# A hybrid decoder step on eight cores: V scratch by pair of heads, w_out cast in DRAM, earlier K quarters, V stores from ScalarE

**Trace summary.** One profiled execution on the slowest core, in us unless ns is written; L12 is line 12 of the kernel. 1 busy time (PEld: TensorE's weight loads), 2 busy tenths in 40 slices (PEclk: granted clock), 3 DMA queues, 4 the chain that ended last, 5 costly groups with the idle time before them and its releaser, 6 DMA issues.

```text
span 1146.3 us, 19473 instructions; the slowest of 8 cores (1133.6 to 1146.3 us)
## 1 busy us (share of the span) xinstructions
PE 1006.5 (88%) x6320; PEld 544.8 (48%) x6320; DVE 532.5 (46%) x909; ACT 453.4 (40%) x791; POOL 235.1 (21%) x248
## 2 busy tenths in 40 slices
PE   1679998999997899797999979699986988989996
PEld 1344444555443344343664446466664655634442
DVE  2565213556664360377216655436552553524333
ACT  2343223545444223444112235565663665621111
POOL 1133102222343470223104411121120111100000
PEclk9989999999998899999999979999997988999998
DMA  9986024566774369500974925999998899434431
GB/s 218 209 184 128 35 94 117 138 165 157 178 197 112 105 121 215 121 1 12 169 126 59 114 38 79 133 149 159 136 150 129 136 162 141 79 114 162 162 133 60
DMA packets 167841, 146.13 MB, mean 127 GB/s; under 512 B 88112, under 2 KB 150832, under 8 KB 162320
## 3 DMA queue, kind: packets, MB, share of 16 engines
q0 software_dynamic: 73936, 55.67, 36.4%
q1 hardware_dynamic: 93808, 89.21, 31.8%
HBM read 165.44 MB, written 34.93 MB: 175 GB/s over the span
## 4 chain that ended last, share of the span: by engine, by line
PE 66%; DMA 15%; DVE 7%; ACT 5%; issue 5%; POOL 1%; SPq 0%; DVEq 0%; ACTq 0%; POOLq 0%
PE ps L643 32%; PE ps L786 11%; DMA arena<-kscr 6%; PE ps L730 6%; DMA arena<-w_in 5%; PE ps L641 5%; PE ps L698 4%; PE ps L717 4%; DMA v_own<-arena 2%; PE ps L627 1%; PE ps L653 1%; ACT arena L884 1%; DMA arena<-b_s 1%; DVE arena L991 1%; DVE arena L1000 1%
## 5 line engine op out<-in xcount | busy, mean ns | idle before, releaser
L643 PE MATMUL ps<-arena 128*128 128x512 bf16 (+1 forms) x2176 | 497.5, 386 | 35.7 <-DMA arena<-w_in 10.4
L643 PEld LDWEIGHTS ps<-arena 128*128 128x128 bf16 (+1 forms) x2176 | 210.4, 99 | 287.3 <-issue 58.4
L1193 POOL TENSOR_TENSOR arena<-arena 128x512 f32<-128x512 f32 (+1 forms) x68 | 101.6, 1494 | 293.6 <-ACT arena L828 293.3
L730 PE MATMUL ps<-arena 128*128 128x352 bf16 (+1 forms) x720 | 142.8, 325 | 4.4 <-DVE arena L1123 3.6
L884 ACT ACTIVATE arena<-ps 128x512 bf16<-128x512 f32 x160 | 94.3, 593 | 102.6 <-PE ps L698 102.3
L786 PE MATMUL ps<-arena 128*128 128x512 bf16 (+1 forms) x576 | 126.3, 383 | 4.9 <-DVE arena L1127 4.9
L977 DVE TENSOR_TENSOR arena<-arena 128x256 f32<-128x256 f32 (+1 forms) x68 | 70.3, 1034 | 121.6 <-ACT arena L828 120.3
L1077 DVE TENSOR_TENSOR arena<-arena 128x512 bf16<-128x512 bf16 x160 | 67.5, 424 | 117.4 <-ACT arena L884 116.7
L698 PE MATMUL ps<-arena 128*128 128x128 bf16 (+2 forms) x296 | 102.2, 428 | 9.1 <-ACT arena L925 5.3
L815 ACT ACTIVATE arena<-ps 128x512 bf16<-128x512 bf16 (+1 forms) x68 | 39.0, 574 | 151.9 <-PE ps L653 151.5
L730 PEld LDWEIGHTS ps<-arena 128*128 128x128 bf16 x720 | 72.5, 104 | 55.2 <-issue 16.7
(11 more groups left out here) (111 smaller groups left out, 900.2 us busy)
## 6 DMA issues: line engine op xcount, KB each, us to landing
arena<-w_in POOLq DMA_DIRECT2D x10, 2048.0 KB, 23.9
arena<-x_halo SPq DMA_DIRECT2D x16, 1024.0 KB, 9.9
arena<-x_own SPq DMA_DIRECT2D x16, 1024.0 KB, 9.7
vscr<-arena SPq DMA_DIRECT2D x48, 192.0 KB, 6.5
kscr<-ck POOLq DMA_DIRECT2D x8, 1024.0 KB, 31.4
arena<-w_in POOLq DMA_DIRECT2D x8, 1024.0 KB, 16.6
arena<-cv POOLq DMA_DIRECT2D x32, 256.0 KB, 10.1
y_own<-arena SPq DMA_DIRECT2D x8, 1024.0 KB, 4.2
```

Source lines behind the costliest of these rows:

```text
L643: ins = E.matmul(out=nbank(k)[0:nt, :], lhsT=xnT[:, j, t0:t0 + nt], rhs=W[:, j, :], start=(j == 0), stop=(j == 15))
L730: ins = E.matmul(out=gbank(g), lhsT=WG[w % 3][:, j, cs:cs + 128], rhs=xnT[:, j, t0:t0 + nt], start=(j == 0), stop=(j == 15))
L1193: E.tensor_tensor(out=rt_.rearrange("p (h f) -> p h f", h=8)[0:nt], in0=raw_.rearrange("p (h f) -> p h f", h=8)[0:nt], in1=C, op=ALU.mult) ...
```

**Timings so far.**

- median of 3 runs: 1150.39 us (1149.84 to 1268.47)
- profiled execution: 1147.87 us, its span on the slowest core 1146.3 us
- TensorE busy: 1006.5 us (88%)
- VectorE / ScalarE / GpSimd busy: 532.5 / 453.4 / 235.1 us
- DMA packets: 167841, of which 88112 under 512 B
- GpSimd's queue (q0) / the hardware queues (q1): 36.4% / 31.8% of 16 engines' span
- chain that ended last: PE 66%, DMA 15%, DVE 7%, ACT 5%

**Reference program.**

```python
z = _rms_norm(x, norm_g) @ w_in                      # (T, 2048) @ (2048, 7168)
q, k, v, ga, u, vc, gb = jnp.split(z, SPLITS, axis=-1)
q, k = _rope(q, pos), _rope(k, pos)                  # 16 heads x 64
u  = jax.nn.gelu(u)
vc = _layer_norm(jax.nn.gelu(vc), ln_g, ln_b)
oa = _dilated_attention(q, k, v)    # windows/dilations (128,1), (512,4), (2048,16), merged by softmax weight
oc = _chunk_mlp(u, vc, w_s, b_s)    # u * (causal 128x128 position mixing of vc, + bias)
a = oa * jax.nn.silu(ga)
c = oc * jax.nn.silu(gb)
y = _rms_norm(x + jnp.concatenate([a, c], axis=-1) @ w_out, final_g)
# also returned: the last k and v rows, and the new k, v and vc of the samples
```

**Patch.** V's scratch becomes one block of 3072 rows by 192 columns for each pair of heads, so that consecutive rows of a pair are contiguous; each V store then writes four pairs. V stores to the scratch and to the output are issued by ScalarE right after its copy instead of by SyncE. w_out is cast to a bf16 scratch in DRAM in 8 pieces of 256 rows, one every four tiles from three tiles ahead of the vc projection, and the loads of w_out take that scratch. The load of a K quarter stands in the order behind the second score of the quarter before last, that of a V quarter where both stood. The three constants of the channel branch get a semaphore each.

```diff
@@ order_p
+        if k >= FIRST_OF_P[4] - 3 and (k - FIRST_OF_P[4] + 3) % 4 == 0 and (k - FIRST_OF_P[4] + 3) // 4 < 8:
+            ev.append(('PW', (k - FIRST_OF_P[4] + 3) // 4))
@@ order_a, after a sample's scores (SQ) and after its values (SP)
             ev.append(('SQ', ns))
             su.append(u)
             ns += 1
+            if ns % 2 == 0 and ns // 2 + 1 < 16:
+                ev.append(('CK', ns // 2 + 1))
...
             if np_ % 2 == 0 and np_ // 2 + 1 < 16:
-                ev.append(('CL', np_ // 2 + 1))
+                ev.append(('CV', np_ // 2 + 1))
@@ build_program
-    vscr = nc.dram_tensor("vscr", [3072, 8 * 192], BF16, kind="Internal").ap()
+    woscr = nc.dram_tensor("woscr", [D, D], BF16, kind="Internal").ap()
+    vscr = nc.dram_tensor("vscr", [8, 3072, 192], BF16, kind="Internal").ap()
-    w_out_v = w_out.rearrange("(j p) c -> p j c", p=128)
+    w_out_v = woscr.rearrange("(j p) c -> p j c", p=128)
-        s_cin = sem("chan_consts_in")
+        s_lng = sem("ln_g_in")
+        s_lnb = sem("ln_b_in")
+        s_bsb = sem("b_s_in")
+        s_pcw = sem("w_out_cast")
@@ scalar_program, eviction of a V tile
-                            if n < 16:
-                                E.wait_ge(s_vbf, v + 1)
+                            E.wait_ge(s_vbf, v + 1)
+                            E.dma_start(out=vscr[4 * (p % 2):4 * (p % 2) + 4, n * 128:n * 128 + 128, :].rearrange("h t c -> t h c"), in_=vbf[v % 2].rearrange("p h a c -> p h (a c)")).then_inc(s_vs[v % 2], 16)
...
                             E.wait_ge(s_vf, OWNV.index(k) + 1)
+                            dst = v_own[t0:t0 + 128, cc:cc + 512] if n < 24 else v_samp[:, cc:cc + 512]
+                            E.dma_start(out=dst, in_=of[o % 3][0:nt, :]).then_inc(s_of[o % 3], 16)
@@ vector_program and gpsimd_program: scale waits for ln_g, bias for ln_b, mixing for b_s
-                    E.wait_ge(s_cin, 48)
+                    E.wait_ge(s_lng, 16)
...
+                        E.wait_ge(s_bsb, 16)
...
-                    E.wait_ge(s_cin, 48)
+                    E.wait_ge(s_lnb, 16)
@@ gpsimd_program
+                elif ev[0] == 'PW':
+                    rs = slice(256 * ev[1], 256 * ev[1] + 256)
+                    E.dma_start(out=woscr[rs, :], in_=w_out[rs, :]).then_inc(s_pcw, 16)
...
+            E.wait_ge(s_pcw, 16 * 8)
             for ev in ORDERA:
-                if ev[0] == 'CL':
+                if ev[0] == 'CV':
@@ load_v
-                E.dma_start(out=Vt[:, 0:16, :], in_=vscr[0:2048, cs].rearrange("(k r) c -> k r c", r=16)).then_inc(s_vin[0], 16)
+                E.dma_start(out=Vt[:, 0:16, :], in_=vscr[hp, 0:2048, :].rearrange("(k r) c -> k r c", r=16)).then_inc(s_vin[0], 16)
...
-                    E.dma_start(out=Vt[:, 25 + 4 * m:29 + 4 * m, :], in_=vscr[1536 + 512 * m:2048 + 512 * m, cs].rearrange("(k r) c -> k r c", r=4)).then_inc(s_vin[2], 16)
+                    E.dma_start(out=Vt[:, 25 + 4 * m:29 + 4 * m, :], in_=vscr[hp, 1536 + 512 * m:2048 + 512 * m, :].rearrange("(k r) c -> k r c", r=4)).then_inc(s_vin[2], 16)
@@ sync_program: the stores of V to vscr and v_own are gone; in the attention
-                elif ev[0] == 'CL':
+                elif ev[0] == 'CK':
                     E.wait_ge(s_qk, SLOT_OF['SQ', 2 * ev[1] - 3] + 1)
                     load_cache_kt(E, ev[1])
```

More of the change, by code:

```diff
@@ L1269, in load_v @@
         def load_v(E, hp, part):
-            cs = slice(hp * 192, hp * 192 + 192)
             if part == 0:
-                E.dma_start(out=Vt[:, 0:16, :], in_=vscr[0:2048, cs].rearrange("(k r) c -> k r c", r=16)).then_inc(s_vin[0], 16)
+                E.dma_start(out=Vt[:, 0:16, :], in_=vscr[hp, 0:2048, :].rearrange("(k r) c -> k r c", r=16)).then_inc(s_vin[0], 16)
             elif part == 1:
-                E.dma_start(out=Vt[:, 16:25, :], in_=vscr[1920:3072, cs].rearrange("(m p) c -> p m c", p=128)).then_inc(s_vin[1], 16)
+                E.dma_start(out=Vt[:, 16:25, :], in_=vscr[hp, 1920:3072, :].rearrange("(m p) c -> p m c", p=128)).then_inc(s_vin[1], 16)
             else:
                 for m in range(3):
-                    E.dma_start(out=Vt[:, 25 + 4 * m:29 + 4 * m, :], in_=vscr[1536 + 512 * m:2048 + 512 * m, cs].rearrange("(k r) c -> k r c", r=4)).then_inc(s_vin[2], 16)
+                    E.dma_start(out=Vt[:, 25 + 4 * m:29 + 4 * m, :], in_=vscr[hp, 1536 + 512 * m:2048 + 512 * m, :].rearrange("(k r) c -> k r c", r=4)).then_inc(s_vin[2], 16)
         def sync_program(E):
@@ L1294, in sync_program @@
                     cc = 512 * (p % 2)
[L1295 to L1299, removed]
-                        o = OWN_OF[k]
[L1301 to L1306, removed]
+                    if k in OWN_OF and p < 2:
+                        o = OWN_OF[k]
+                        dst = k_own[t0:t0 + 128, cc:cc + 512] if n < 24 else k_samp[:, cc:cc + 512]
+                        E.wait_ge(s_rof, OWNK.index(k) + 1)
                         E.dma_start(out=dst, in_=of[o % 3][0:nt, :]).then_inc(s_of[o % 3], 16)
@@ L1314, in sync_program @@
                     E.sem_inc(s_xfree, 1)
-                    E.dma_start(out=lng, in_=ln_g.partition_broadcast(128)).then_inc(s_cin, 16)
-                    E.dma_start(out=lnb, in_=ln_b.partition_broadcast(128)).then_inc(s_cin, 16)
-                    E.dma_start(out=bsb.rearrange("p g t -> p (g t)"), in_=b_s.partition_broadcast(128)).then_inc(s_cin, 16)
+                    E.dma_start(out=lng, in_=ln_g.partition_broadcast(128)).then_inc(s_lng, 16)
+                    E.dma_start(out=lnb, in_=ln_b.partition_broadcast(128)).then_inc(s_lnb, 16)
+                    E.dma_start(out=bsb.rearrange("p g t -> p (g t)"), in_=b_s.partition_broadcast(128)).then_inc(s_bsb, 16)
                     E.wait_ge(s_vsf, 1)
```

**Effect.** The kernel now needs 0.88% more time.

The change made the kernel slightly slower: 1158.26 us (median of 7) against 1150.27 us (median of 7), ratio 1.0088, 95% interval 1.0052 to 1.0124, so 6 to 14 us.

A forecast was written before the change was run, and what follows sets the result against it. The prediction took TensorE's feeding by DMA, chiefly in the attention stage, as the bound. Its terms: 1150 - 30 (attention) - 8 (ScalarE's stores) - 2 (semaphore) + 6 (V-store pieces) + 8 (casts) = 1124 us, range 1092 to 1152 us.

The forecast's parts named there:

- the term of 6 us for the V stores: K and V tiles: V stores of 512 pieces instead of 128, with two buffers and consecutive V tiles, cost some 6 us.
- ScalarE's V stores: V tiles: issuing V stores from ScalarE removes the 8.0 us TensorE waited on ScalarE held at the v_own buffer.
- The casts of w_out: Before the attention: first four or five casts fit into 475 to 543 us, last three mix with w_in loads: 8 us lost.
- The split semaphore: Channel branch: splitting the constants' semaphore gains perhaps 2 us.
- The attention: Attention stage: all 22.2 us of TensorE's K-quarter waits go, and about 8 us more for the granted clock: 30 us gained.
- The rival: Before attention: late w_in and gate weights behind three 31.4 us casts stall TensorE about 35 us; about 1155 us; no own chance.

**Why the prediction was wrong.**

The forecast was 1124 us, 2.3% faster, in a range of 1092 to 1152 us; the kernel took 1158.26 us, 0.9% slower.

**The main cause.** The layout by pair of heads turns each V store of 192 KB from 128 pieces of 1536 bytes into 512 pieces of 384 bytes. Beside the x loads and the casts of cache keys these land in 13.5 us instead of 6.6 us (median from 200 to 300 us of the span), the two V staging buffers stay occupied, ScalarE waits to evict, and TensorE waits for the PSUM bank: 34.7 us in all on the slowest core, 8.0 us before. The layout by itself, put on the kernel before, delays the end of K and V by 33.4 us and makes the kernel slower by the ratio 1.0243; with the old layout put back into the changed kernel, K and V end 34.9 us sooner. With pieces of 768 bytes only 2.6 us of the delay are left. In total time the layout costs some 14 us in the changed kernel (ratio to the kernel before 1.0088 with it, 0.9967 with the old layout), 20 us where the casts are left out (1.0054 and 0.9883) and 28 us on the kernel before: more than the whole loss of 10 us.

**The step that failed.** It is the term of 6 us for the V stores; the runs showed 33 to 35 us at the end of K and V. The prediction saw the mechanism (stores of 512 pieces, two buffers, V tiles in a row) and mis-sized it. It took the landing time from V loads of as many pieces and bytes, 8.8 us against 6.5 us, and counted only the V tiles that stand in a row. The stores landed in 10.6 us at the median and in up to 20.9 us, and half of the delay came in the middle of the stage, where x loads and casts of cache keys run beside them: 17 us by the 40th of 48 V tiles, 34 us by the last. The loss goes with the longest landings and not with the medians: a buffer is wanted again after some 15.6 us there (an estimate from the spacing of the copies before), and on the profiled cores stores of 256 pieces took at most 13.4 us and cost 2.6 us, stores of 512 pieces with a median of only 10.2 us, but of up to 23.8 us, cost 33.4 us. The landing time is not the store's alone: the same stores landed in 2.1 us from 100 to 200 us, where little ran beside them. The Trainium skill, in "DMA: Bandwidth & Descriptors", section "Specifications", puts the least transfer for full rate at 512 bytes and says that a smaller one is done as a read-modify-write. The loss here lies on the other side of that line (384 bytes 34.9 us, 768 bytes 2.6 us), but the landing time grows from 1536 to 768 bytes too (6.8 to 8.2 us), so the runs don't show that the line is the cause.

**ScalarE's V stores: an 8 us gain that did not come.** TensorE's wait on ScalarE, which was held at the v_own buffer, was to vanish with the issue from ScalarE. It did not: with the old layout put back and the stores still on ScalarE it was 7.4 us, 8.0 before, and v_own's stores landed in 9.5 us, 8.8 before. With layout and casts undone, the attention began at 677.4 us, 676.9 before, and putting only the stores back on SyncE's queue left the time as it was (ratio 1.0097, 1.0088 with the change). The buffers wait for landings, and in these runs the V stores did not land sooner from ScalarE's queue (10.6 us at the median, 10.0 from SyncE's).

**The casts of w_out: near in size, wrong in place.** They were put at 8 us: the first four or five were to fit into the channel norm, the last three to mix with w_in loads in the stage behind it, from 543 to 673 us of the kernel before. That stage is no longer than it was (144.7 us from the first u tile to the first score in both), though its DMA share rose from 0.79 to 0.97. Three casts that ran in the quiet channel norm landed in some 8 us each, not 31.4. The first, which the prediction did not place, falls on the last V stores: without the casts the attention begins 13.8 us sooner, 12.6 us of which are gained before the first GELU. With the old layout the casts cost as much (692.1 and 677.4 us at the first score), but there they delay the bias of the channel norm, which lands in 20.8 us. They give back 3.6 us in the attention. By the ratios the casts cost 4 us net in the layout by pair and 10 in the old one, and where the V stores went out from SyncE, the attention began only 1.3 us later with the casts than without (704.6 and 703.3 us), so their price is not settled.

**The split semaphore: about 2 us were forecast.** From the first GELU to the first u tile the time fell from 72.0 to 65.5 us. With the layout alone and one semaphore for all three constants it was 65.9 us, so there the split is not needed for it. In the old layout without casts, with the split, it was 66.2 us; whether the split brought those 5.8 us was not tried by itself.

**The attention: the right direction, and too much.** 30 us were forecast (22.2 us of waits for K quarters and 8 us more, for the granted clock); the medians over the cores show 18.3 us, the slowest cores 26. The 22.2 us were those of the slowest core; over the eight cores the waits were 11.8 to 22.2 us, with a median of 16.2. They are gone, but not through the V loads: with the layout alone they were 26.5 us and the attention 325.2 us, as before, though the 768 KB V loads landed in 7.7 us instead of 17.4. With layout and casts undone, where the K quarters go early and V is loaded as of old, it took 313.3 us, 9 us less than on the same cores before, and the waits for K quarters fell by about as much (from 11.8 to 18.9 us to 2.6 to 9.1 us). The casts bring it from 309.8 to 306.2 us in the layout by pair and from 313.3 to 306.3 us in the old one; with the casts there the layout makes no difference. That the order of the K quarters brings those 9 us follows from what was left in that kernel; it was not tried by itself.

**The rival.** The prediction's way to the other side, 1155 us, had the w_in pieces and gate weights stalled behind casts on one queue. The time came out near it (1158.26 us) by chance, as the cause did not: that stage lost nothing.

**What to carry to other kernels.**

A layout that makes loads contiguous makes the stores scattered; price the store beside the traffic of its own stage, and its longest landings against the time until its buffer is wanted again, not by its median elsewhere. Faster transfers gained nothing here where the order of issue set the wait: the earlier place of the K quarters helped, and V loads more than twice as fast did not. A large background copy should not start where buffers are already waiting for stores to land, or where a short stage waits for small loads that gate it.

**What the runs showed of the hardware.**

The landing of a store to DRAM hardly depended on its pieces while little else ran (1.9 us for 128, 2.0 for 256, 2.1 for 512), and strongly beside x loads and casts (7.6, 10.2 and 13.5 us from 200 to 300 us, all three from ScalarE's queue). With 512 pieces it made little difference to the median over the kernel whether the stores came from the same queue as the x loads (10.0 us) or from a queue of their own (10.6 us). Beside each other, from 200 to 300 us, it shifted who waited: on one queue the stores landed in 11.3 us and the loads of x_own in 15.7, on two queues in 13.5 and 8.5 us.

A cast from float32 to bf16 in DRAM of 1024 KB took 25.5 us to land at the median, but anything from 8 us in the quiet channel norm to 62 us beside the w_in loads. From 520 to 584 us:

```profile
woscr<-w_out POOLq DMA_DIRECT2D x4, 1024.0 KB, 8.1
```

The 512 KB load of b_s, issued on another queue while a cast ran, took 19.5 us; with the casts left out it took 7.3 us.
